# Fourteen places instead of twelve for the weight blocks of the expert layers

## The edit

The list of places gets two entries that are not in the ring: `work[2048:4096]` (the wide work buffer) and `u[:, 0]` (the modulated tiles). From the last load of the third phase of the first pass of each expert layer on, loads take places from a list `order`, the two spare ones first and then in turn with the twelve; before that load, and from the left-over loop on, the twelve are used alone. The first use of a spare place waits until PE has filled the layer norm's second tile and the last tile of transposes. Each load now keeps the number of the load before it on its place. Three semaphores are given up for the two that the new places need: the scaled distances share one with the context input (both are waited for together), and the condition uses a step counter of ACT.

```diff
+SPARE = 2
...
+        places = [ring[:, r, :] for r in range(RING)] + [W(2048, SLOT), u[:, 0].rearrange("p k s -> p (k s)")]
+        order, last_on, ends = list(range(RING)), [None] * (RING + SPARE), []
...
         def new_load(src, rel):
-            r = state["n"] % RING
+            r = order.pop(0)
+            order.append(r)
             per_pos[r] += 1
-            loads.append((r, per_pos[r], src, rel))
-            state["n"] += 1
+            loads.append((r, per_pos[r], src, rel, last_on[r]))
+            last_on[r] = len(loads) - 1
+
+        def more_places(l):
+
+            order[0:0] = [RING, RING + 1]
+            last_on[RING:] = [("spare", tile0[f"ln{l}a"] + 1), ("spare", tile0[f"route{l}t"] + 3)]
+
+        def ring_only():
+
+            order[:] = [r for r in order if r < RING]
+            ends.append([(r, last_on[r]) for r in order])
...
                     for rank in ranks:
+                        if (i, ph) == (0, 2) and rank == ranks[-1]:
+                            more_places(l)
                         new_load((l, rank, ph), ("phase", 6 * i + ph + 1))
...
             moe_end.append(len(loads))
+            ring_only()
...
                         for j in range(GRP if ph < 3 else 0):
-                            kind, v = loads[moe_end[l] - RING + GRP * ph + j][3]
+                            kind, v = loads[ends[l][GRP * ph + j][1]][3]
...
                         for j in range(GRP):
-                            r = (moe_end[l] + GRP * ph + j) % RING
+                            r = ends[l][(GRP * ph + j) % RING][0]
                             expert_load(l, e[j], ph, r, mloaded[l][r])
...
-                elif n >= RING:
+                elif before is not None:
-                    kind, v = loads[n - RING][3]
-                    if kind == "tile":
+                    spare = isinstance(before, tuple)
+                    kind, v = before if spare else loads[before][3]
+                    if kind in ("tile", "spare"):
                         is_filled(sp, v)
...
-                            act.wait_ge(second_in, 16)
+                            act.wait_ge(second_in, 32)
...
-            pool.dma_start(dist, a["first"][:, 1536:1920]).then_inc(dist_in, 16)
+            pool.dma_start(dist, a["first"][:, 1536:1920]).then_inc(second_in, 16)
```

More of the change, by code:

```diff
@@ L376, in build @@
         loads = []
-        state = {"t": 0, "n": 0, "x": ALL_BANKS, "at": 0, "ctx": 0}
-        per_pos = [0] * RING
+        state = {"t": 0, "x": ALL_BANKS, "at": 0, "ctx": 0}
+        per_pos = [0] * (RING + SPARE)
+        places = [ring[:, r, :] for r in range(RING)] + [W(2048, SLOT), u[:, 0].rearrange("p k s -> p (k s)")]
+        order, last_on, ends = list(range(RING)), [None] * (RING + SPARE), []
         bank_of, nth, ahead = [], [], []
@@ L518, in expert_jobs @@
             moe_end.append(len(loads))
-            assert all(v[3][0] in ("phase", "context") for v in loads[-RING:]) and MAX_GROUPS <= 8
+            ring_only()
+            assert all(loads[n][3][0] in ("phase", "context") for _, n in ends[l]) and MAX_GROUPS <= 8
         def winograd_jobs(name, g, sources):
@@ L745, in build @@
         moved = [sem(f"bank{i}_moved") for i in range(8)]
-        loaded = [sem(f"slot{i}_loaded") for i in range(RING)]
+        loaded = [sem(f"slot{i}_loaded") for i in range(RING + SPARE)]
         mloaded = [[sem(f"moe{l}_slot{i}_loaded") for i in range(RING)] for l in range(2)]
@@ L751, in build @@
         first_in = sem("first_stack_loaded")
-        second_in = sem("context_loaded")
+        second_in = sem("context_and_distances_loaded")
         rope_in = sem("rope_loaded")
-        cond_done = sem("condition_ready")
         condrep_done = sem("condition_copied")
@@ L800, in build @@
         x_part = sem("residual_in_part")
-        dist_in, x_in = sem("distances_loaded"), sem("input_loaded")
+        x_in = sem("input_loaded")
         c_sq, c_cent, c_u = sem("ctx_squares"), sem("ctx_scaled"), sem("ctx_modulated")
@@ L833, in expert_load @@
                     src = a["moe_w2"][l, at, ph - 4].rearrange("a p (k n) -> p (a k) n", n=D)
-                dst = ring[:, r, :].rearrange("p (k n) -> p k n", n=src.shape[2])
+                dst = places[r].rearrange("p (k n) -> p k n", n=src.shape[2])
                 sp.dma_start(dst, src).then_inc(landed, 16)
@@ L866, in _ @@
             more = None
-            for n, (r, count, src, _) in enumerate(loads):
+            for n, (r, count, src, _, before) in enumerate(loads):
                 if n in moe_end:
@@ L883, in _ @@
                     elif kind == "phase":
-                        sp.wait_ge(moe[loads[n - RING][2][0]]["phase"], v)
+                        sp.wait_ge(moe[loads[before][2][0]]["phase"], v)
                     else:
@@ L922, in slot @@
             def slot(n):
-                r, count, src, _ = loads[n]
+                r, count, src = loads[n][0:3]
                 pe.wait_ge(loaded[r], 16 * count)
-                return ring[:, r, :].rearrange("p (k n) -> p k n", n=src.shape[2])
+                return places[r].rearrange("p (k n) -> p k n", n=src.shape[2])
             def panel_slots(name):
@@ L1448, in ranked @@
                         pe.wait_ge(loaded[r], 16 * count)
-                        return ring[:, r, :]
+                        return places[r]
                     def between(at):
@@ L1991, in even @@
                     table(LOG)
-                    act.wait_ge(chain_a, b + 1)
+                    act.wait_ge(chain_a, b + 2)
                     f(sb_l, sb_l, ACT.Ln, bias=K("one")).then_inc(sb_e, 1)
@@ L2246, in _ @@
             act.wait_ge(cols_in, 16)
-            f(cond[:, :], cols[:, 0:24], ACT.Silu).then_inc(cond_done, 1)
+            f(cond[:, :], cols[:, 0:24], ACT.Silu).then_inc(chain_a, 1)
             spread(0)
@@ L2314, in dots @@
                 for i in range(s0, s1):
-                    r, count, _, _ = loads[dot_at[L, i]]
+                    r, count = loads[dot_at[L, i]][0:2]
                     dve.wait_ge(loaded[r], 16 * count)
                     for c in range(2):
-                        w = ring[:, r, D * c:D * c + D]
+                        w = places[r][:, D * c:D * c + D]
                         v = dve.tensor_tensor_reduce(out=w, in0=w, in1=spread_in[n], scale=1.0,
@@ L2494, in even @@
                 dve.wait_ge(chain_v, cnt["chain"])
-                dve.wait_ge(cond_done, 1)
+                dve.wait_ge(chain_a, 1)
                 dve.wait_ge(ident_in, 16)
@@ L2614, in odd @@
                 is_moved(dve, T("lam"))
-                dve.wait_ge(dist_in, 16)
+                dve.wait_ge(second_in, 32)
                 step(tt(tiny[:, 4:5], tiny[:, 3:4], tiny[:, 2:3], ALU.subtract))
```

## The program it belongs to

```python
def hierarchical_moe(h, ...):                      # 256 tokens, 32 experts in 4 groups, 2 experts per token
    group_logits = xt @ w_group + b_group          # one group per token, then the top 2 of its 8 experts
    expert_id = grp[:, None] * EXPERTS_PER_GROUP + top_idx
    ...
    def expert_block(args):                        # w1, w3: 1024 x 512, w2: 512 x 1024, all fp32
        xb, e = args
        return (jax.nn.silu(xb @ w1[e]) * (xb @ w3[e])) @ w2[e]
    ...

def first_block(x, c, ...):
    for l in range(2):
        ...
        x = layer_norm(alpha * x + (1.0 + g1) * mix, ln1_g[l], ln1_b[l])
        u = x * (1.0 + sc2) + sh2
        f = hierarchical_moe(u, ...)
        x = layer_norm(alpha * x + (1.0 + g2) * f, ln2_g[l], ln2_b[l])

def reference(x, c, ...):
    return second_block(first_block(x, c, ...), ...)
```

## The kernel as it stood

| what | value |
|---|---|
| time, median of 3 | 2238.68 us |
| profiled execution: own time, span | 2236.32 us, 2234.5 us |
| PE busy | 2054.6 us (92%) |
| DVE, ACT busy | 988.0 us (44%), 460.8 us (21%) |
| q1 (the ring's queue) | 664.84 MB, 72.8% of 16 engines' span |
| chain that ended last | PE 73%, DMA 15%, DVE 7% |
| of that chain, DMA into the ring from the expert weights | 13% |
| expert loads | 360 of 1024 KB, 15.6 us from issue to landing |

### One profiled run, no edit

How to read it: one execution, slowest core, us unless ns; L and a number is a source line. 1 busy time by engine, 2 the same in 40 slices (tenths; PEclk the granted TensorE clock), 3 DMA queues, 4 the chain that set the end, 5 groups by cost and what they waited for, 6 DMA issues and landing times.

```text
span 2234.5 us, 32360 instructions
## 1 busy us (share of the span) xinstructions
PE 2054.6 (92%) x12976; PEld 1503.9 (67%) x12976; DVE 988.0 (44%) x2220; ACT 460.8 (21%) x1068; POOL 14.5 (1%) x28
## 2 busy tenths in 40 slices
PE   4999998988999699898989898789999999999999
PEld 3776653445666375675646455457799998579999
DVE  4635435411210155551121142137767684665555
ACT  1122223302000030430000211034621103352100
POOL 0000000000000000000000000000000000000000
PEclk8999999999999899999999999989999999999999
DMA  9989899999999999159989999891145764413430
GB/s 393 420 346 390 342 401 421 421 421 408 376 420 410 421 372 367 58 220 421 421 352 420 421 421 416 332 388 76 39 183 234 280 246 166 152 60 114 189 133 20
DMA packets 94755, 675.40 MB, mean 302 GB/s; under 512 B 10624, under 2 KB 11936, under 8 KB 13200
## 3 DMA queue, kind: packets, MB, share of 16 engines
q1 hardware_dynamic: 92352, 664.84, 72.8%
q0 software_dynamic: 1536, 5.34, 0.7%
q10 hardware_dynamic: 720, 3.15, 0.4%
HBM read 672.24 MB, written 1.05 MB: 301 GB/s over the span
## 4 chain that ended last, share of the span: by engine, by line
PE 73%; DMA 15%; DVE 7%; ACT 2%; issue 2%; SPq 0%; DVEq 0%; ACTq 0%
PE bank L920 72%; DMA ring<-in_moe_w 13%; ACT work L1807 1%; DMA ring<-in_even_w_in 1%; DVE res L2879 1%; DVE work L2941 1%; PE bank L1585 1%; DVE work L2993 1%; DVE res L2431 0%; ACT scratch L1807 0%; SPq L835 0%; DMA const<-in_const 0%; DVE scratch L2456 0%; DVE res L2427 0%; PE bank L1115 0%
## 5 line engine op out<-in xcount | busy, mean ns | idle before, releaser
L920 PE MATMUL bank<-u,ring 128*128 128x256 f32 (+1 forms) x2560 | 462.6, 338 | 15.0 <-DMA ring<-in_even_w_in 8.3
L920 PE MATMUL bank<-ring,work 128*32 128x512 f32 (+2 forms) x2880 | 395.1, 636 | 84.1 <-DMA ring<-in_moe_w 75.6
L920 PEld LDWEIGHTS bank<-u,ring 128*128 128x128 f32 x2560 | 408.5, 191 | 59.9 <-issue 19.5
L920 PEld LDWEIGHTS bank<-ring,work 128*32 128x32 f32 (+2 forms) x2880 | 115.8, 119 | 319.7 <-issue 314.6
L920 PE MATMUL bank<-scratch,ring 128*128 128x256 f32 (+1 forms) x1648 | 321.8, 350 | 5.3 <-ACT scratch L1807 5.2
L920 PEld LDWEIGHTS bank<-scratch,ring 128*128 128x128 f32 x1648 | 273.6, 192 | 58.9 <-issue 24.9
L1807 ACT ACTIVATE work<-bank 128x512 f32<-128x512 f32 (+2 forms) x155 | 78.5, 510 | 888.5 <-PE bank L920 745.2
L920 PE MATMUL bank<-work 128*128 128x128 f32 (+4 forms) x1296 | 200.2, 326 | 20.5 <-DVE res L2879 12.5
L920 PEld LDWEIGHTS bank<-work 128*128 128x128 f32 (+2 forms) x1296 | 167.1, 193 | 50.8 <-issue 25.7
L920 PE MATMUL bank<-scratch,work 128*128 128x128 f32 (+2 forms) x1200 | 148.7, 288 | 1.1 <-ACT scratch L1807 1.1
L920 PEld LDWEIGHTS bank<-scratch,work 128*128 128x128 f32 (+1 forms) x1200 | 133.5, 186 | 8.2 <-issue 3.8
(11 more groups left out here) (285 smaller groups left out, 1932.1 us busy)
## 6 DMA issues: line engine op xcount, KB each, us to landing
ring<-in_moe_w SPq DMA_DIRECT2D x360, 1024.0 KB, 15.6
ring<-in_w_ada_t SPq DMA_DIRECT2D x52, 1024.0 KB, 12.1
ring<-in_w_ada SPq DMA_DIRECT2D x44, 1024.0 KB, 13.3
ring<-in_w_gate_up SPq DMA_DIRECT2D x44, 1024.0 KB, 6.9
ring<-in_ctx_gate_up SPq DMA_DIRECT2D x22, 1024.0 KB, 17.3
ring<-in_w_down SPq DMA_DIRECT2D x22, 1024.0 KB, 6.9
ring<-in_even_w_in SPq DMA_DIRECT2D x14, 1024.0 KB, 14.4
ring<-in_odd_w_in SPq DMA_DIRECT2D x12, 1024.0 KB, 9.5
```

Source lines behind the costliest of these rows:

```text
L920: return pe.matmul(o, l, r, start=start, stop=stop, skip_group_check=True)
```

## Forecast, written ahead of the run

The weight stream was taken to bound both expert layers through queue stalls for want of places. Gains of 5.0 us (second layer) and 2.2 us (first) sum to 7.2 us: 2238.7 - 7.2 gives 2231.5 us, between 2228.5 and 2235.5 us.

## On the chip

The edit saved 0.67% of the run time.

The kernel with the change takes 2222.94 us (median of 4 runs, 2220.82 to 2226.22), the kernel before beside it 2238.09 us (4 runs). The ratio is 0.9933 with a 95% interval of [0.9916, 0.9950]: 15 us faster, twice the 7.2 us that were forecast. The profiled execution took 2222.59 us for a span of 2220.7 us.

The account below looks back on a forecast made before the run.

Parts of the forecast that it names:

- The weight stream sets the pace in the expert layers, and only its stalls can be gained: Both expert layers: PE waits for expert blocks at 421 GB/s, so only time the queue stands still for places counts.
- Second layer: 5.0 us of the 9.0 us stall behind the one-expert pass: Second expert layer, 1160 to 1180 us: two more places fill 5.0 us of 9.0 us idle, kept to the passes' end.
- First layer: the stall around 250 us is not reached: First expert layer: a load waits for a context block's place, and the new places come only behind it; no gain.
- First layer: only the stall at 320 to 340 us is left, 2.2 us: First expert layer: this stall of 0.9 + 1.3 = 2.2 us can be filled and counts, as PE's long wait follows.
- At most two blocks, 5.0 us, per layer: Each expert layer: two more places let the queue run at most two blocks, 5.0 us, further ahead.
- The left-over loop eats the lead (the way to no gain): Left-over loop, both layers: back on twelve places, it loses the lead if the last pass ends no earlier; 2238.5 us.
- The shared semaphores cost nothing: Semaphore shared by context and distances: their loads go out one behind the other, so it was priced at nothing.

## Review

### Why the prediction was half of what was measured

The main cause of the 15 us (2238.09 to 2222.94 us, ratio 0.9933 [0.9916, 0.9950]) is that the weight stream stands still less for want of a free place: at four points of the first expert layer together 3.2 us instead of 10.8 us (counted in 2.5 us windows), and at the long stall of the second layer 4.3 us instead of 9.0 us. In the traces the first layer became 9.5 us shorter and the second 4.4 us. With the places in the first layer alone the ratio to the kernel before was 0.9964 (8.1 us), in the second alone 0.9980 (4.5 us), and in each of these two traces the other layer kept its length within 0.3 us.

Below, the stream's lead is how much earlier than in the kernel before the same number of bytes has gone by, and the computing's lead is how much earlier the fifth pass of the first layer ends; both are counted from the layer norm ahead of the layer.

**The weight stream sets the pace in the expert layers, and only its stalls can be gained.** Right. The stream moved 421 GB/s before and after where it did not stand still, PE's busy time is 2054.6 and 2054.0 us, and what changed is the waiting. The Trainium skill, DMA: Bandwidth & Descriptors, Where 436 GB/s comes from, puts the ceiling of the 16 engines' ports at 435.2 GB/s; the 421 GB/s read here are 97% of that, which leaves 3% for a faster transfer.

**Second layer: 5.0 us of the 9.0 us stall behind the one-expert pass.** Right in mechanism and nearly in size: about 4.7 us of the stall went and the layer became 4.4 us shorter. Ahead of the last 32 matmuls of the left-over group the layer was 5.3 us ahead; it lost 0.9 us of that in them, as they took 6.06 instead of 5.17 us. In both traces the granted clock was 0.50 (1.2 GHz) for the first 3.2 us of them, after 4.9 us without work before the change and 4.6 us after it; over the rest it was 0.98 before and 0.76 after. The sum passed over a further 10.8 us of idle queue in this layer, at 1390 to 1445 us, where the loads of the left-over loop go out on twelve places and SyncE waited 42.1 us for PE; 9.9 us of it are left after the change, at 1390 to 1430 us. Whether more places would help there was not tried.

**First layer: the stall around 250 us is not reached.** Right: it idles the queue for 7.6 us from 245 to 260 us before and for 6.6 us after. That the queue stands behind a context block's place there was read from the code and was not tried on the chip.

**First layer: only the stall at 320 to 340 us is left, 2.2 us.** Wrong, and this is the step that failed: in place of 2.2 us the layer became 9.5 us shorter in the trace, and the kernel 8.1 us faster with the places in this layer alone. Three more stalls were passed over: 1.0 us at 515 to 525 us, 5.9 us at 590 to 600 us and 1.4 us at 670 to 680 us. The page's slices showed them, as 408, 376 and 410 GB/s where others have 420 and 421. At each of them SyncE waited 13.8 us for PE. The stream's lead rose by 2.8, 1.1, 2.3 and 1.7 us over the four stalls, which makes 7.9 of its 9.5 us; 1.2 us was there at 272 us already, which is no gain, since it was 0.9 us in the trace in which the first layer used no new place. That split is of one pair of traces: the sum of the four stalls was 10.8 us in that trace too, but its last one was 0.1 us instead of 1.5 us, so the 1.7 us there are not shown to be the places' own. The Trainium skill, Perfetto Trace Analysis, Optimization Strategy, says that "the same gap repeating for a stretch of the kernel on the engine that should be saturated" can mean too little SBUF for the next tile. The trace agrees: the longest wait for a place was 13.8 us at each of the three stalls, which are a pass apart, and with two more megabytes the queue's idle time there fell from 1.0, 5.9 and 1.4 us to 3.1 us at the middle one and nothing at the others.

**At most two blocks, 5.0 us, per layer.** Wrong as a bound. Two more places let the stream be two blocks further ahead of the computing, and the computing itself moves ahead. Between the stalls PE waits for blocks (17 us at 602 us and 17 us at 678 us before), so a lead of the stream becomes a lead of PE, and the next stall adds to that. Behind the stall near 595 us the stream's lead was that of the computing plus 2.49 us per extra place, to within 0.2 us: 2.8 + 5.0 against 7.8 read with two places, 3.3 + 2.5 against 5.8 with one, 5.3 + 0 against 5.3 with the places given back before it. With one place in the first layer alone the kernel gained 7.4 us (0.9967 [0.9956, 0.9978]), nearly as much as with two: the other three stalls are about as long as one block (2.49 us) or shorter.

**The left-over loop eats the lead (the way to no gain).** It did not happen: the last pass ended earlier by the stream's lead, 9.5 us in the first layer, as PE had waited for blocks before it.

**The shared semaphores cost nothing.** No cost was seen in the trace of the change: the norm ahead of the first expert layer starts at 220.75 us before and 220.90 us after. It is not settled, though: in three of the five other traces with the same semaphores that norm started at 222.4 to 222.5 us, in two at 220.8 us, and there is one trace of the kernel before.

What stays open: the lead that the computing has taken up by the end of the fifth pass was 2.8 to 5.3 us in three traces whose programs are alike up to the stall near 595 us. With the places used only before that stall the kernel gained 3.6 us and only behind the stall at 515 to 525 us 4.9 us; together that is about the whole first layer, but neither size was forecast well, for this reason. The two layers alone make 8.1 + 4.5 = 12.6 us of the 15 us; the rest lies within the intervals.

### What to carry to other kernels

Where a stream of loads sets the pace, add up its idle time over the whole stretch, stall by stall, and look for slices a few per cent below the plateau; a stall of 6 us was 376 against 421 GB/s there. At the stall near 595 us each place more was worth one block, counted beyond the lead of what consumes the blocks. Where the consumer waits for the stream between the stalls, such gains add up, so the idle time of all stalls bounds the gain, and not the number of places; that was seen here in one layer. One place may therefore bring most of what two bring (7.4 and 8.1 us here, with intervals that overlap).

### What the runs showed that was not expected

The stream's position a short way into the first layer, at 272 us, was between -2.0 and +1.2 us against the kernel before in six traces, though no program had gained anything there. In the trace with the places late in the first layer alone, the second layer was 2.8 us shorter than before, though no new place was used in it. So one pair of traces does not tell a difference of up to three microseconds in a layer's length from chance; what can be read from it are the stalls, followed one by one, and their sum. The kernel before itself ran between 2232.67 and 2240.68 us over 36 runs beside the experiments.
